# Holding back the second row tile's last up-projection in seven feed-forward stages of a fused five-block network

## The diff under test

In seven of the eight feed-forward stages (all but the last one of the fourth layer) the last block's hidden columns are treated separately for the two row tiles. TensorE does both halves of `up(10, m, 0)` first, then `up(10, 0, 1)`, transposes the gate of row tile 0 alone, and finishes the sums of row tile 0. The last up-projection of row tile 1, `up(10, 1, 1)`, comes after `y0_done`. Its Silu and split stand on ScalarE behind the norm's `normal(0)`, its gate product and low part on VectorE behind `stats(0)`, and TensorE waits for that low part before `turn_norm`. The releases of the units of block 10 move accordingly.

```diff
--- before.py
+++ after.py
@@ -154,6 +154,10 @@
         if st.get("bare"):
             made.pop("xh_ready")
             made.pop("xl_ready")
+        if st["kind"] == "ffn":
+            st["late"] = st["layer"] < DEPTH - 1 or st["w"] == 0
+            if st["late"]:
+                made.update(gt_done=FIT + 1, gh_ready=FIT + 1, gl_ready=FIT + 1)
         if st["kind"] == "attn":
             mla, col = st["mix"] == "mla", st["mix"] == "col"
             fills = (2 if mla else 1.5) * NH // 2
@@ -844,6 +848,8 @@
                     split_hi(act, ahead[0] - 1)
                 if kind == "norm":
                     normal(0)
+                    if prev.get("late"):
+                        last_rows()
                     turned(0)
                     if u < n_units and (ahead[u] == 2 or prev["kind"] == "oproj"):
                         split_hi(act, u + 1)
@@ -857,20 +863,34 @@
 
                 if kind == "ffn":
                     A, D = ffn_units(u)
+                    def silu(i, t, b=b, A=A):
+
+                        if t == 0:
+                            act.wait_ge(sem("h0_done"), b("h0_done", 0) + i + 1)
+                        else:
+                            act.wait_ge(sem("unit_used"), A(i) + 2)
+                        if i:
+                            act.wait_ge(sem("g_made"), b("g_made", 0) + 2 * i - 1 + t)
+                        act.activation(sg[:, t, :], ps[:, 4 + t, 0:256], ACT.Silu).then_inc(sem("silu_done"), 1)
+
+                    def gated_high(i, t, n, b=b, D=D):
+
+                        act.wait_ge(sem("gt_done"), b("gt_done", 0) + n)
+                        act.wait_ge(sem("unit_used"), D(i - 2) + 1)
+                        c, tok = 2 * (i % 2), slice(t * P, (t + 1) * P)
+                        act.activation(oh[:, c:c + 2, tok], ps[:, 6, :].rearrange("p (c s) -> p c s", c=2)[:, :, tok], ACT.Copy).then_inc(sem("gh_ready"), 1)
+
                     for i in range(FIT):
                         split_hi(act, A(i) + ahead[u])
                         if i:
                             split_hi(act, A(i) + 1 + ahead[u])
                         if u == 0 and i in (3, 4):
                             steps(i - 3)
-                        for t in range(NT):
-                            if t == 0:
-                                act.wait_ge(sem("h0_done"), b("h0_done", 0) + i + 1)
-                            else:
-                                act.wait_ge(sem("unit_used"), A(i) + 2)
-                            if i:
-                                act.wait_ge(sem("g_made"), b("g_made", 0) + 2 * i - 1 + t)
-                            act.activation(sg[:, t, :], ps[:, 4 + t, 0:256], ACT.Silu).then_inc(sem("silu_done"), 1)
+                        silu(i, 0)
+                        if st["late"] and i == FIT - 1:
+                            gated_high(i, 0, FIT)
+                            break
+                        silu(i, 1)
                         if i == 0:
                             split_hi(act, A(0) + 1 + ahead[u])
                         if 0 < i < FIT - 1:
@@ -881,6 +901,11 @@
                         c = 2 * (i % 2)
                         act.activation(oh[:, c:c + 2, :], ps[:, 6, :].rearrange("p (c s) -> p c s", c=2), ACT.Copy).then_inc(sem("gh_ready"), 1)
                     split_hi(act, D(FIT - 2) + ahead[u])
+
+                    def last_rows(silu=silu, high=gated_high):
+
+                        silu(FIT - 1, 1)
+                        high(FIT - 1, 1, FIT + 1)
 
                 if kind == "index":
                     n = st["j"]
@@ -1312,15 +1339,29 @@
 
                 if kind == "ffn":
                     A, D = ffn_units(u)
+                    def gate_rows(i, t, b=b):
+
+                        dve.wait_ge(sem("silu_done"), b("silu_done", 0) + 2 * i + t + 1)
+                        if i and t == 0:
+                            dve.wait_ge(sem("gt_done"), b("gt_done", 0) + i)
+                        dve.tensor_tensor(gt[:, t, :], sg[:, t, :], ps[:, 4 + t, 256:512], ALU.mult).then_inc(sem("g_made"), 1)
+
+                    def gated_low(i, t, n, b=b):
+
+                        dve.wait_ge(sem("gh_ready"), b("gh_ready", 0) + n)
+                        c, tok = 2 * (i % 2), slice(t * P, (t + 1) * P)
+                        dve.tensor_tensor(ol[:, c:c + 2, tok], ps[:, 6, :].rearrange("p (c s) -> p c s", c=2)[:, :, tok],
+                                          oh[:, c:c + 2, tok].bitcast(F32), ALU.subtract).then_inc(sem("gl_ready"), 1)
+
                     for i in range(FIT):
                         split_lo(dve, A(i) + ahead[u])
                         if i:
                             split_lo(dve, A(i) + 1 + ahead[u])
-                        for t in range(NT):
-                            dve.wait_ge(sem("silu_done"), b("silu_done", 0) + 2 * i + t + 1)
-                            if i and t == 0:
-                                dve.wait_ge(sem("gt_done"), b("gt_done", 0) + i)
-                            dve.tensor_tensor(gt[:, t, :], sg[:, t, :], ps[:, 4 + t, 256:512], ALU.mult).then_inc(sem("g_made"), 1)
+                        gate_rows(i, 0)
+                        if st["late"] and i == FIT - 1:
+                            gated_low(i, 0, FIT)
+                            break
+                        gate_rows(i, 1)
                         if i == 0:
                             split_lo(dve, A(0) + 1 + ahead[u])
                         if 0 < i < FIT - 1:
@@ -1332,6 +1373,11 @@
                         if u == 0 and i in (1, 2, 3, 5):
                             steps((1, 2, 3, 5).index(i))
                     split_lo(dve, D(FIT - 2) + ahead[u])
+
+                    def last_rows(rows=gate_rows, low=gated_low):
+
+                        rows(FIT - 1, 1)
+                        low(FIT - 1, 1, FIT + 1)
 
                 if kind == "index":
                     n = st["j"]
@@ -1753,12 +1799,12 @@
                         return token_major(pe, ps[:, 4 + t, :], A(i) + m, 0, 512, t, range(4), 512,
                                            k0=4 * m, first=m == 0, final=m == 1, only=only)
 
-                    def gturn(i):
-                        pe.wait_ge(sem("g_made"), b("g_made", 0) + 2 * i + 2)
+                    def gturn(i, ts=range(NT)):
+                        pe.wait_ge(sem("g_made"), b("g_made", 0) + 2 * i + 1 + ts[-1])
                         if i:
-                            pe.wait_ge(sem("gl_ready"), b("gl_ready", 0) + i)
+                            pe.wait_ge(sem("gl_ready"), b("gl_ready", 0) + i + (ts[0] > 0))
                         for c in range(2):
-                            for t in range(NT):
+                            for t in ts:
                                 last = pe.transpose(ps[:, 6, c * S + t * P:c * S + t * P + P], gt[:, t, c * P:(c + 1) * P], ident[:, :])
                         last.then_inc(sem("gt_done"), 1)
 
@@ -1815,6 +1863,28 @@
                             last = dn(i - 1, t, 1)
                         used(last)
                     e = FIT - 1
+                    if st["late"]:
+                        unit_ready(pe, A(e))
+                        pe.wait_ge(sem("g_made"), b("g_made", 0) + 2 * e - 1)
+                        up(e, 0, 0)
+                        unit_ready(pe, A(e) + 1)
+                        up(e, 1, 0).then_inc(sem("h0_done"), 1)
+                        pe.wait_ge(sem("g_made"), b("g_made", 0) + 2 * e)
+                        used(up(e, 0, 1))
+                        dn_ready(e - 1)
+                        gturn(e, [0])
+                        dn(e - 1, 0, 0)
+                        dn(e - 1, 0, 1)
+                        dn_ready(e)
+                        by_columns(lambda c, ns: dn(e, 0, c, ns)).then_inc(sem("y0_done"), 1)
+                        used(up(e, 1, 1))
+                        dn(e - 1, 1, 0)
+                        gturn(e, [1])
+                        used(dn(e - 1, 1, 1))
+                        pe.wait_ge(sem("gl_ready"), b("gl_ready", 0) + FIT + 1)
+                        turn_norm(st["next"], 0)
+                        used(by_columns(lambda c, ns: dn(e, 1, c, ns)))
+                        continue
                     dn(e - 1, 0, 0)
                     gturn(e)
                     dn(e - 1, 0, 1)
```

## What the kernel has to compute

```python
D_MODEL, SEQ, DEPTH, D_FF = 1024, 256, 4, 2816

def swiglu(x, w13, w2):
    gate, up = jnp.split(x @ w13, 2, axis=-1)
    return (jax.nn.silu(gate) * up) @ w2

def first_block(x, ...):
    for i in range(DEPTH):
        x = layer_norm(ALPHA * x + 0.5 * swiglu(x, ffn1_w13[i], ffn1_w2[i]), ln_g[i, 0], ln_b[i, 0])
        ...
        x = layer_norm(ALPHA * x + y, ln_g[i, 1], ln_b[i, 1])
        x = layer_norm(ALPHA * x + 0.5 * swiglu(x, ffn2_w13[i], ffn2_w2[i]), ln_g[i, 2], ln_b[i, 2])
    return x
```

## The kernel as it stood

| quantity | value |
|---|---|
| time, median of three | 2638.6 us |
| the profiled execution, time | 2644.53 us |
| the profiled execution, span | 2642.7 us |
| mean granted TensorE clock | 0.976 |
| PE busy | 2514.6 us (95%) |
| DVE busy | 1522.9 us (58%) |
| ACT busy | 1186.6 us (45%) |
| mean DMA rate | 158 GB/s |

### Its profile

One profiled execution on the slowest core, in us unless ns is written; L12 is line 12 of the kernel. 1 busy time (PEld: TensorE's weight loads), 2 busy tenths in 40 slices (PEclk: granted clock), 3 DMA queues, 4 the chain that ended last, 5 costly groups with the idle time before them and its releaser, 6 DMA issues. The chain is left out here.

```text
span 2642.7 us, 32684 instructions
## 1 busy us (share of the span) xinstructions
PE 2514.6 (95%) x13221; PEld 2115.9 (80%) x13221; DVE 1522.9 (58%) x2151; ACT 1186.6 (45%) x1491; POOL 398.1 (15%) x467
## 2 busy tenths in 40 slices
PE   8998999999999999999789999998999988999998
PEld 6887878888888788888777888887878867888897
DVE  5546564464455644645555446447565656897554
ACT  5544454444444544444354444434454454444443
POOL 0001210000001100000130000001259502671000
PEclk9999999999999999999999999999999989999999
DMA  7554335555543355555225555554335531235453
GB/s 237 188 180 144 124 117 190 191 168 186 188 144 128 129 190 191 174 184 185 77 97 167 186 190 174 186 170 144 128 112 191 191 128 64 96 113 191 159 185 127
DMA packets 314966, 417.04 MB, mean 158 GB/s; under 512 B 18761, under 2 KB 273090, under 8 KB 314818
## 3 DMA queue, kind: packets, MB, share of 16 engines
q1 hardware_dynamic: 314818, 414.96, 48.7%
HBM read 413.87 MB, written 1.05 MB: 157 GB/s over the span
## 5 line engine op out<-in xcount | busy, mean ns | idle before, releaser
L460 DVE TENSOR_TENSOR wlo<-raw,whi 128x2048 fp32r<-128x2048 f32 (+3 forms) x402 | 918.2, 2290 | 633.5 <-ACT whi L452 632.6
L452 ACT ACTIVATE whi<-raw 128x2048 fp32r<-128x2048 f32 (+3 forms) x402 | 747.2, 1866 | 441.9 <-DMA raw<-in_ffn_w_dram 393.3
L573 PE MATMUL ps<-whi,xh 128*128 128x512 f32 (+4 forms) x2056 | 786.9, 383 | 23.7 <-DVE wlo L460 16.1
L574 PE MATMUL ps<-wlo,xh 128*128 128x512 f32 (+4 forms) x2056 | 776.2, 378 | 0.0
L575 PE MATMUL ps<-whi,xl 128*128 128x512 f32 (+4 forms) x2056 | 776.1, 378 | 0.0
L573 PEld LDWEIGHTS ps<-whi,xh 128*128 128x128 f32 x2056 | 396.8, 193 | 100.5 <-issue 21.3
L575 PEld LDWEIGHTS ps<-whi,xl 128*128 128x128 f32 x2056 | 396.3, 193 | 68.9
L574 PEld LDWEIGHTS ps<-wlo,xh 128*128 128x128 f32 x2056 | 397.2, 193 | 65.3
L573 PE MATMUL ps<-whi,oh 128*128 128x512 f32 x960 | 386.7, 403 | 3.3 <-DVE wlo L460 2.2
L575 PE MATMUL ps<-whi,ol 128*128 128x512 f32 x960 | 375.1, 391 | 0.0
L574 PE MATMUL ps<-wlo,oh 128*128 128x512 f32 x960 | 374.2, 390 | 0.0
(11 more groups left out here) (294 smaller groups left out, 2393.1 us busy)
## 6 DMA issues: line engine op xcount, KB each, us to landing
raw<-in_ffn_w_dram SPq DMA_DIRECT2D x352, 512.0 KB, 4.8
raw<-in_ffn_w_dram SPq DMA_DIRECT2D x88, 1024.0 KB, 4.9
raw<-in_w_ff_dram SPq DMA_DIRECT2D x32, 1024.0 KB, 5.3
raw<-in_w_out_dram SPq DMA_DIRECT2D x20, 1024.0 KB, 4.9
raw<-in_w_in_dram SPq DMA_DIRECT2D x20, 1024.0 KB, 5.1
raw<-in_dsa_w_in_dram SPq DMA_DIRECT2D x32, 512.0 KB, 4.5
raw<-in_dsa_w_in_dram SPq DMA_DIRECT2D x12, 1024.0 KB, 5.1
raw<-in_fox_w_in_dram SPq DMA_DIRECT2D x16, 512.0 KB, 4.5
```

Of the source, the lines that this page charges most:

```text
L452: act.activation(hi(u)[:, 0:w], raw[:, (slot[u] + 1) % SLOTS, 0:w], ACT.Copy).then_inc(sem("hi_ready"), 1)
L460: dve.tensor_tensor(lo(u)[:, 0:w], raw[:, (slot[u] + 1) % SLOTS, 0:w], hi(u)[:, 0:w].bitcast(F32), ALU.subtract).then_inc(sem("lo_ready"), 1)
L573: pe.matmul(o, ah, bh, start=start, stop=False, skip_group_check=True)
L574: pe.matmul(o, ah, bl, start=False, stop=False, skip_group_check=True)
```

## On the chip

The kernel now needs 0.75% more time.

The changed kernel took 2660.8 us (median of four, 2659.2 to 2667.2), the kernel before 2638.8 us (median of four beside them). The ratio is 1.0075, with a 95% interval of 1.0042 to 1.0108: slower, by 11 to 29 us. The profiled executions have spans of 2642.7 us before and 2659.5 us after, 16.8 us apart, at the same mean granted clock of 0.976.

A forecast was written before the change was run, and what follows sets the result against it. TensorE was taken as the bound; the norm's transposes starting 2.7 us later in each of seven stages gave 19 us slower, 2657 us. Expected range 2646 to 2666 us, with chances of 0.08 faster, 0.24 same and 0.68 slower.

The forecast's parts named there:

- At most 1.3 us could be won in a stage: End of a feed-forward stage: TensorE idles 0.96 us plus a quarter us; about 1.3 us winnable, 9 us in all.
- The first stall: TensorE wants row tile 0's gate at 190.5, VectorE makes it at 191.79 behind a low split; TensorE stalls 1.9 us.
- The earlier sums win nothing: First rows' sums end at 198.4 instead of 199.7, but VectorE's next low split until 199.95 keeps the norm's time.
- The second stall: At the held-back gate's transposes: Silu and gate product come behind the norm, so TensorE waits from 202.4 to 204.4, 2.0 us.
- The sum, 2.7 us a stage: Norm's transposes start at 206.1 instead of 203.36, 2.7 us later; over seven stages 19 us slower.

## Looking back

### Why the prediction was right

The prediction was 2657 us, 19 us slower, from two new stalls of TensorE in each of the seven changed stages. Measured were 2660.8 us against 2638.8, ratio 1.0075 (1.0042 to 1.0108). The main cause is that the change asks earlier for results that VectorE's unchanged queue can't give earlier: with the two low splits moved behind the two gates on VectorE (and the first rows' Silu ahead of a split on ScalarE), and all else of the change kept, the kernel took 0.998 (0.9965 to 0.9995) of the time before, so the whole loss was in that order.

1. **At most 1.3 us could be won in a stage.** TensorE idled only 0.96 us ahead of the norm's transposes in the kernel before, and a quarter of a us for the gate's low part (together 1.2, which the prediction rounded up). With both new stalls removed the norm's first transposes came 1.5 us earlier than in the kernel before, so the size was right to 0.2 us there; 0.5 us of it was left at the second transposes, since one of the moved splits delayed what followed.
2. **The first stall: gate of row tile 0 behind a weight split, 1.9 us.** Measured 1.85 us in the first stage, 1.5 to 2.9 in the others. The split on VectorE had started at 189.58 and the gate followed at 191.79 in the kernel before; in the changed one both kept their places to 0.1 us on the clock of before while TensorE came one block earlier. The Trainium skill, "Trainium Architecture — The Big Picture", section "Inside one NeuronCore", says that each engine works through its own instruction stream and that they meet only at semaphores; the trace agrees, with that 0.1 us.
3. **The earlier sums win nothing, since the next low split holds the norm.** Right: the statistics began behind that split in both kernels (199.78 and 199.87 on the clock of before). With the weight unit released one block earlier the split started 2.8 us earlier, the statistics began at the sums' end, and the kernel took 1.0033 (1.0019 to 1.0046) of the time before.
4. **The second stall: the held-back gate queued behind the norm, 2.0 us in each stage.** Right in kind in four of the seven stages, and too long: it was 1.50 us in the first and 1.71 in three others. The hand-overs were shorter than I had allowed: in the changed kernel's trace the Silu started at 205.04, 0.1 us before the norm's operation on VectorE ended (205.18), the gate product 0.4 us later. With the gate product moved into VectorE's wait for the reciprocal root, the stall fell to 0.24 us and the kernel to 1.0033 (1.0016 to 1.005). In the second, the fourth and the sixth stage TensorE hardly waited there. The granted clock had fallen to about half for 1.3 to 3 us behind the first stall, and the slower matmuls filled the time in which TensorE would have waited. The prediction had no term for this. Its total held there (2.5 to 2.9 us a stage) because the held-back gate, queued behind the norm, set the end all the same; that the fall stayed hidden is in part luck.
5. **The sum, 2.7 us a stage.** The norm's transposes came 2.3 us later in the first stage, and from norm to norm the other six stages took 2.3 to 2.9 us more; the seven sum to 17.8 us, and the span grew by 16.8. So the term of the second stall was over-sized, and 19 us was a little high for the traces (the medians differ by 22, with an interval of 11 to 29 us).

The two stalls are not two independent costs. With the first gate moved ahead of the split that held it, the first stall went and the second grew from 1.50 to 3.47 us, because the norm's place, fixed by the second split, sets the end of both. That kernel's time was 1.0099 (1.0077 to 1.012) of the time before, and its seven stages took 9.8 us more than the changed kernel's, as the clock fell behind the one long stall with nothing left to hide it (below).

### What to carry to other kernels

Before moving a block on the bound engine, list what it will ask for earlier and see where that result stands in the in-order queue of the engine that makes it: a result behind another engine's bulk work doesn't come earlier because it is asked for earlier (here the gate product kept its time to 0.1 us). The repair is to move the bulk work (here two 2.29 us splits) behind the short, urgent operations, and to look at what it then delays. Removing one stall ahead of another proves nothing about the time until the place that sets the end of both has moved.

### What the runs showed of the hardware

The granted clock fell behind some of TensorE's stalls of 1.9 to 3.8 us, and what that cost depended on what followed. In the kernel with the first rows' gate moved ahead of a split, TensorE idled 3.3 to 3.8 us in one piece, and in six of seven stages the granted clock then fell to half: in the first stage it was 0.50 in the mean from 204.5 to 210.4 us, that is 1.2 GHz, and back at 1.00 (2.4 GHz) from 210.5 us.

The stretches' view of that kernel:

```profile
196.00:200.00 4.00, 4.00 (x20) 3.30 (x19) 1.96 (x1) 1.92 (x1) 0.00 (x0) 1.00 0.00 0
...
204.50:210.40 5.90, 5.90 (x19) 5.03 (x20) 2.09 (x6) 2.08 (x6) 0.00 (x0) 0.50 0.26 77
210.50:214.00 3.50, 3.50 (x17) 2.87 (x16) 2.72 (x6) 0.97 (x2) 0.05 (x1) 1.00 0.51 167
```

Matmuls of 512 columns started 0.43 us apart there and 0.23 us apart before and after. The Trainium skill, "TensorE: Matmul & The Clock Gate", section "Wait — 56ns, not 53.3ns?", has 426.7 ns for 512 columns at 1.2 GHz and 215.7 ns at 2.4 GHz: the trace agrees at the low clock (0.43 us), and at full clock its 0.23 us is a little longer.

The length of the stall alone did not decide it. In that kernel a stall of 3.30 us in the fifth stage had slow matmuls behind it, and one of 3.50 us in the seventh left the clock at 1.00. In the changed kernel two stages had a first stall of 2.24 us each: in the second stage matmuls slowed to 0.43 us apart 1 us later, in the third they didn't. They slowed behind 2.02 and 2.91 us in the fourth and the sixth stage too, and not behind 1.49 to 1.85 us in the other three. The shortest stall with slow matmuls behind it was one of 1.88 us, in the kernel with the held-back gate product in VectorE's wait for the reciprocal root. What else decides it stays open.

The changed kernel's timeline at the first stall of the second stage and at its held-back gate's transposes, with no wait ahead of them, and at the first stall of the third stage:

```profile
547.83 0.41 PE L1808 MATMUL ps<-ident,gt 128*128 128x128 f32 x2 [2.24 <-DVE gt L1347]
...
549.02 0.63 PE L578 MATMUL ps<-wlo,oh 128*128 128x512 f32 x1
...
549.45 0.63 PE L579 MATMUL ps<-whi,ol 128*128 128x512 f32 x1
...
559.25 0.38 PE L1808 MATMUL ps<-ident,gt 128*128 128x128 f32 x2
...
741.06 0.41 PE L1808 MATMUL ps<-ident,gt 128*128 128x128 f32 x2 [2.24 <-DVE gt L1347]
```

The stretches' view, with the clock behind either stall:

```profile
550.00:560.00 10.00, 10.00 (x42) 8.04 (x41) 5.25 (x8) 3.29 (x4) 0.55 (x1) 0.88 0.07 21
...
740.00:750.00 10.00, 8.94 (x41) 7.45 (x42) 4.79 (x7) 2.30 (x2) 0.00 (x0) 1.00 0.33 105
```

In the second stage the loss fell into time that TensorE would have waited for the held-back gate anyway, so that it cost little: the three stages with such a fall took 2.6, 2.6 and 2.9 us more than before, the other four 2.2 to 2.9. In the kernels with the second stall removed such a fall is no longer hidden. With the weight unit released earlier, the sixth stage had a stall of 3.27 us with slow matmuls behind it (clock 0.52 from 1589 to 1591 us) and took 3.3 us more than in the kernel before, the fourth (clock 0.83 in the 10 us around its stall) 2.2 us more, and the four others after the first 0.2 to 0.7 us. So 5.5 of the 10.3 us by which its span stayed above that of the kernel before lie in those two stages. In the kernel with the held-back gate product in VectorE's wait for the reciprocal root, three stages had such a fall and took 2.2, 2.2 and 3.1 us more than before, the three others after the first 0.6 to 1.0 us.
